# A hybrid decoder layer on eight cores: every second run of 512 tokens for each core, with one prefix tile beside each main tile

### What does this kernel compute?

```python
D_MODEL, SEQ, BATCH, DEC_BATCH, DEC_SEQ = 1024, 8192, 4, 128, 4    # D_FF = 2816, LRU_WIDTH = 512
def decoder_layer(x, ...):
    z = x @ w_in + b_in                          # columns: xr 512, gate 512, q 512, k 128, v 128
    xc = causal_conv([history, xr], conv_w)      # width 4, over the tokens
    r, i = sigmoid(xc @ w_a + b_a), sigmoid(xc @ w_x + b_x)      # block diagonal
    a = exp(-8 * r * softplus(-lru_lambda))
    h_t = a_t * h_{t-1} + sqrt(1 - a_t**2) * (i * xc)_t          # a scan over the whole sequence
    y_lru = gelu(gate) * h
    y_attn = windowed_attention(rope(q), rope(k), v, window=128) # a query sees 128 keys back
    mixed = [rms_norm(y_lru), rms_norm(y_attn)]
    h1 = layer_norm(ALPHA * x + mixed @ w_out + b_out)
    h2 = layer_norm(ALPHA * h1 + (silu(h1 @ w_gate) * (h1 @ w_up)) @ w_down)
    # besides h2: the last conv, LRU, key and value state of the prompt and of the decode rows
```

### What does the change do?

The two cores of a sequence now take alternate runs of 512 tokens. The 512 tokens before a main tile are its prefix tile (numbered PX + n), so the state passes from main tile n - 1 through prefix tile n to main tile n. The front keeps one prefix tile (T0) and M0: 4 units with 16 of the side steps; side steps 16 to 71 follow with no unit beside them. Each of the seven later main tiles gets a prefix tile of its own: its xr projection and a key/value projection of its last 128 tokens (in place of keys carried from the tile before) in the join, two of its convolutions in the join and two in the gate/up stretch, its gates and its four scans in the gate/up stretch. The convolutions of half the channel blocks of the seven moved prefix tiles go from TensorE (`conv_pe`) to VectorE. Some places are shared anew: the attention output lies in the weight buffer wgu, and the first weight loads of a tile wait for it to be read.

```diff
-NT_PRE = 8
 NT_MAIN = 8
-M0 = NT_PRE
-TEND = NT_PRE + NT_MAIN
+T0 = 7
+M0 = 8
+TEND = M0 + NT_MAIN
 SMP = -1
-NU = 2 * (NT_PRE + 1)
+PX = 100
+NU = 4
 
 
...
+JOIN = -1
+
+
+P_CONV, M_CONV = (JOIN, JOIN, 2, 9), (0, 1, 12, 14)
+P_CAST, M_CAST = (JOIN, JOIN, 3, 10), (1, 2, 13, 15)
+P_GATE, M_GATE = (1, 2, 5, 11), (3, 4, 15, 16)
+P_EXP, M_EXP = (2, 2, 11, 11), (4, 4, 16, 16)
+P_NEG, M_NEG = (3, 3, 13, 13), (5, 5, 17, 17)
+P_ROOT, M_ROOT = (6, 6, 14, 14), (6, 6, 18, 18)
+P_SCAN, M_SCAN = (7, 8, 15, 16), (10, 11, 21, 22)
+MIXL = (12, 13, 22, 23)
 SQ_ADD = (24, 25, 26)
 SUMS = ATT_AT + 8
...
-LN2_STAT = (2, 4, 5, 6)
-LN2_ROOT = 7
-LN2_MUL = (5, 7, 13, 14)
-LN2_ADD = (11, 11, 14, 16)
-Y_STORE = (15, 15, 18, 20)
-X_LOAD = (18, 19, 21, 21)
+LN2_STAT = (3, 4, 6, 6)
+LN2_ROOT = 14
+LN2_MUL = (15, 17, 18, 18)
+LN2_ADD = (19, 19, 20, 20)
+Y_STORE = (20, 20, 21, 21)
+X_LOAD = (7, 8, 9, 10)
+DN_AHEAD = 17
...
+        return None if T in (SMP, T0) else T0 if T == M0 else T - PX - 1 if is_pfx(T) else T + PX
+
     def slot_of(T, c):
-        return (smp_slot if T == SMP else main_slot if T > M0 else pre_slot)[c]
+        return (smp_slot if T == SMP else pfx_slot if is_pfx(T) else main_slot if T > M0 else m0_slot if T == M0 else t0_slot)[c]
+
+    def hist_of(T, c):
+        return hist[:, 1 if T == T0 or is_pfx(T) else 0, c, :]
 
     def sq_of(T, c):
 
-        if T > M0:
-            return slot_of(T, c).xc
-        return gates[c] if c < 2 and T != SMP else slot_of(T, c).y1
+        return slot_of(T, c).xc if T > M0 else slot_of(T, c).x0 if T == M0 else slot_of(T, c).y1
+
+    wgu_y = wgu[:, :, :, :, :].rearrange("p a b c d -> p (a b c d)").bitcast(F32)
 
     def yat_of(n, s):
...
@@ -569,40 +613,29 @@
                     att_qk(M0, it)
 
         def front():
-            front_xr(0, 0)
-            front_xr(0, 1)
+            front_xr(T0, 0)
+            front_xr(T0, 1)
             for u in range(NU):
                 if u == 1:
                     pe.wait_ge(*c_gate.all())
                 for h in range(2):
                     if u:
-                        lru_gates((u - 1) // 2, 2 * ((u - 1) % 2) + h)
+                        lru_gates(T0 + (u - 1) // 2, 2 * ((u - 1) % 2) + h)
                     side(4 * u + h)
                     if h == 0:
-                        conv_pe(u // 2, 2 * (u % 2) + 1)
-                    if u + 1 == NU:
-                        pe.wait_ge(*(l_v[M0, 3, "C3"] if h else l_a[M0, 2, "XE"]))
-                        proj_fm(M0, h, 512 + h * 128, gt_ps(M0, h), "GT")
+                        conv_pe(T0 + u // 2, 2 * (u % 2) + 1)
                 for h in range(2):
                     if u + 1 < NU:
-                        front_xr((u + 1) // 2, 2 * ((u + 1) % 2) + h)
-                if u + 2 == NU:
-                    for c in (2, 3):
-                        pe.wait_ge(*a_a[M0, 12 + c, "EXP"])
-                        proj_fm(M0, c, 512 + c * 128, gt_ps(M0, c), "GT")
+                        front_xr(T0 + (u + 1) // 2, 2 * ((u + 1) % 2) + h)
                 side(4 * u + 2)
                 side(4 * u + 3)
             lru_gates(M0, 2)
             lru_gates(M0, 3)
-
-            pe.wait_ge(*xt_lane(M0 + 1)[M0 + 1])
             for c in range(4):
-                pe.wait_ge(*(l_a[M0, c, "GE"] if c < 2 else l_a[M0, 3, "TI"]))
-                proj_fm(M0 + 1, c, c * 128, xr_ps(M0 + 1, c), "XR")
-            pe.wait_ge(*a_v[M0, 3, 1, "SCL"])
-            sum_sq(M0)
-            pe.wait_ge(*l_a[M0 + 1, 0, "XE"])
-            proj_fm(M0 + 1, 0, 512, gt_ps(M0 + 1, 0), "GT")
+                pe.wait_ge(*(l_a[M0, 2, "XE"], l_v[M0, 3, "C3"], l_a[M0, 3, "TR"], l_a[M0, 3, "TI"])[c])
+                proj_fm(M0, c, 512 + c * 128, gt_ps(M0, c), "GT")
+            for k in range(4 * NU, NSIDE):
+                side(k)
             for s in range(4):
                 mix_transposes(M0, s)
...
@@ -647,7 +680,9 @@
                 pe.wait_ge(*q_a[n, 2, "KTC"])
                 pe.wait_ge(*q_a[n, 3, "KTC"])
             for c in range(4):
-                if k == GATE[c]:
+                if k == P_GATE[c]:
+                    lru_gates(PX + n, c)
+                if k == M_GATE[c]:
                     lru_gates(n, c)
             if ATT_AT <= k < ATT_AT + 8:
...
@@ -780,33 +816,42 @@
                                  ident_b[0:nt, 0:nt])
             m.then_inc(*o_p.tick(n, s, "HT"))
 
-        def proj(n, before):
-
-            if before > M0:
-                pe.wait_ge(*xt_lane(n)[n])
-                for c in range(4):
-                    pe.wait_ge(*f_v[before - 1, 1, c, "DN"])
-                    proj_fm(n, c, c * 128, xr_ps(n, c), "XR")
-            for dh in range(2):
-                pe.wait_ge(*o_v[before, 2, dh, "H"])
+        def proj(n, last):
+
+            p = PX + n
+            pe.wait_ge(*xt_lane(p)[p])
+            for c in range(4):
+                if last > M0:
+                    pe.wait_ge(*f_v[last - 1, 1, c, "DN"])
+                else:
+                    pe.wait_ge(*(l_a[M0, c, "GE"] if c != 2 else l_v[M0, "RV"]))
+                proj_fm(p, c, c * 128, xr_ps(p, c), "XR")
+            pe.wait_ge(*o_v[last, 2, 1, "H"])
+            qkv_proj(p, 3, False)
+            pe.wait_ge(*xt_lane(n)[n])
+            for c in range(4):
+                pe.wait_ge(*l_a[p, c, "XE"])
+                proj_fm(n, c, c * 128, xr_ps(n, c), "XR")
+            pe.wait_ge(*o_v[last, 2, 0, "H"])
             qkv_proj(n, 0, True)
             for s in range(2):
-                h_transposes(before, s)
+                h_transposes(last, s)
             for c in range(4):
-                if before > M0 or c:
-                    pe.wait_ge(*l_a[n, c, "XE"])
-                    proj_fm(n, c, 512 + c * 128, gt_ps(n, c), "GT")
+                pe.wait_ge(*l_a[n, c, "XE"])
+                proj_fm(n, c, 512 + c * 128, gt_ps(n, c), "GT")
             for s in range(2):
-                pe.wait_ge(*o_a[before, s, "HTC"])
+                pe.wait_ge(*o_a[last, s, "HTC"])
             qkv_proj(n, 1, True)
             pe.wait_ge(*l_a[n, 0, "GE"])
             qk_transposes(n, 0, True)
-            h_transposes(before, 2)
+            qk_transposes(p, 3, False)
+            h_transposes(last, 2)
             pe.wait_ge(*q_v[n, 0, "BV"])
+            pe.wait_ge(*q_v[p, 3, "BV"])
             qkv_proj(n, 2, True)
             pe.wait_ge(*l_a[n, 1, "GE"])
             qk_transposes(n, 1, True)
-            h_transposes(before, 3)
+            h_transposes(last, 3)
             pe.wait_ge(*q_v[n, 1, "BV"])
             qkv_proj(n, 3, True)
 
...
 # ScalarE and VectorE, mix(n, k): both tables are gone through at each step
+            p = PX + n
+                if k == P_GATE[c]:
+                    gate_tanh(p, c)
+                if k == M_GATE[c]:
+                    gate_tanh(n, c)
...
+                if k == P_SCAN[c]:
+                    u_second(p, c)
+                    scan(p, c)
+                    carry(p, c)
                 if k == M_SCAN[c]:
...
 # VectorE, join
+                for c in range(2):
+                    if P_CONV[c] == JOIN:
+                        conv(PX + n + 1, c)
+                qkv(n + 1, 0, 1, True)
+                if n == M0:
+                    ve.memset(vaug[:, 0, :, 64:65], 1.0)
+                qkv(PX + n + 1, 3, 0, False)
+                for s in range(1, 4):
                     qkv(n + 1, s, s + 1, True)
...
 # VectorE, ffn_prod(T, f)
+            if not is_last(T):
+                if f == 10:
+                    ve.wait_ge(*l_v[PX + T + 1, 0, "HC"])
+                if f == 16:
+                    ve.wait_ge(*l_v[PX + T + 1, 3, "HC"])
...
 # GpSimd: order of the loads and casts
+        for i in range(1, 6):
+            gu_cast(i)
+        residual(M0)
+        xT_load(PX + M0 + 1)
+        xT_load(M0 + 1)
         gu_cast(6)
         gu_cast(7)
+        for i in range(4):
+            dn_cast(i)
...
 # SyncE, gu_load(T, f), f < 3
-                sp.wait_ge(*f_p[T - 1, 19 + (f - 1) % 3, "U"])
+                sp.wait_ge(*(a_v[T, 3, "SS"] if f == 2 else a_v[T, 2 * f + 1, "YN"]))
```

More of the change, by code:

```diff
@@ L284, in emit @@
     c_dn = [lane("c_dn%d" % i, 16) for i in range(4)]
-    d_xt = [lane("d_xt%d" % i, 16) for i in range(5)]
+    d_xt = [lane("d_xt%d" % i, 16) for i in range(4)]
     d_x = [lane("d_x%d" % s, 16) for s in range(4)]
@@ L956, in side @@
                 mix_copy(T, 0)
+            if k == Q_M0MIX:
+                ac.wait_ge(*o_p[T, 0, 1, "Y"])
+                for c in range(4):
+                    lru_mix(M0, c)
             if k == Q_LN_ROOT:
@@ L1000, in front @@
             for c in range(4):
-                lru_mix(M0, c)
-            xr_evac(M0 + 1, 0)
-            xr_evac(M0 + 1, 1)
+                gate_evac(M0, c)
+            for k in range(4 * NU, NSIDE):
+                side(k)
             rms_sqrt(M0)
-            xr_evac(M0 + 1, 2)
-            xr_evac(M0 + 1, 3)
             for s in range(4):
@@ L1053, in h_copy @@
```

(90 more changed lines are left out.)

325 lines of the change are left out of this document (176 added, 149 removed).

### Where does the old version spend its time?

How to read it: one execution, slowest core, us unless ns; L and a number is a source line. 1 busy time by engine, 2 the same in 40 slices (tenths; PEclk the granted TensorE clock), 3 DMA queues, 4 the chain that set the end, 5 groups by cost and what they waited for, 6 DMA issues and landing times.

```text
span 1757.3 us, 27199 instructions; the slowest of 8 cores (1733.0 to 1757.3 us)
## 1 busy us (share of the span) xinstructions
PE 1559.2 (89%) x8124; PEld 720.4 (41%) x8282; DVE 1157.1 (66%) x2196; ACT 864.8 (49%) x1471; POOL 116.5 (7%) x82
## 2 busy tenths in 40 slices
PE   4667776579999999999999999999999999988995
PEld 1333332234434444444454445444544454434532
DVE  2686787666647784786588658855886678564316
ACT  2787867836623662366236524742474167313200
POOL 2200002000110010002000200020002000200000
PEclk9788888789999999999999999999999999998998
DMA  9999992282543374237414750475056415622545
GB/s 142 166 144 122 116 120 75 34 163 79 184 140 70 101 224 138 59 125 229 128 40 138 241 122 29 143 242 127 25 173 214 110 37 169 217 76 82 170 138 186
DMA packets 96149, 230.26 MB, mean 131 GB/s; under 512 B 17060, under 2 KB 36644, under 8 KB 95272
## 3 DMA queue, kind: packets, MB, share of 16 engines
q1 hardware_dynamic: 66440, 186.59, 34.0%
q0 software_dynamic: 29568, 41.93, 19.2%
HBM read 252.64 MB, written 37.10 MB: 165 GB/s over the span
## 4 chain that ended last, share of the span: by engine, by line
PE 68%; issue 9%; DVE 9%; ACT 6%; DMA 5%; another core or an unknown queue 1%; DVEq 1%; ACTq 0%; SPq 0%; POOL 0%; POOLq 0%
PE ps L719 15%; PE ps L681 14%; PE ps L696 13%; PE ps L385 7%; PE ps L762 4%; PE ps L394 3%; PE ps L428 2%; DMA wgu<-wgu_b 2%; PE ps L620 2%; PE ps L744 1%; DMA wdn<-wdn_b 1%; DVE xh L1178 1%; PE ps L432 1%; DMA w_in_sb<-w_in 1%
## 5 line engine op out<-in xcount | busy, mean ns | idle before, releaser
L681 PE MATMUL ps<-h1T,wgu 128*128 128x512 bf16 x1383 | 336.5, 380 | 6.9 <-DMA wgu<-wgu_b 3.8
L696 PE MATMUL ps<-h1T,wgu 128*128 128x512 bf16 x1363 | 331.9, 379 | 2.2 <-DVE hidT L1520 0.8
L719 PE MATMUL ps<-wdn,hidT 128*128 128x512 bf16 x1197 | 280.9, 379 | 12.7 <-DVE xh L1178 7.9
L1520 DVE TENSOR_TENSOR hidT<-hs_sb,ps 128x512 bf16<-128x512 f32 x176 | 120.7, 686 | 172.2 <-PE ps L696 90.2
L681 PEld LDWEIGHTS ps<-h1T,wgu 128*128 128x128 bf16 x1408 | 137.1, 98 | 169.6 <-issue 13.0
L696 PEld LDWEIGHTS ps<-h1T,wgu 128*128 128x128 bf16 x1408 | 137.6, 98 | 165.1 <-issue 2.3
L719 PEld LDWEIGHTS ps<-wdn,hidT 128*128 128x128 bf16 x1232 | 114.2, 98 | 147.6 <-issue 26.9
L1178 DVE SCALAR_TENSOR_TENSOR xh<-xh,st,vrow_sb 128x1024 f32<-128x1024 f32 (+1 forms) x132 | 168.7, 1283 | 7.2 <-DVE st L1495 0.3
L1061 ACT ACTIVATE hs_sb<-ps 128x512 f32<-128x512 f32 x176 | 102.6, 593 | 120.6 <-PE ps L683 61.7
L1012 ACT ACTIVATE pg_sb<-ps 128x512 bf16<-128x512 f32 x128 | 69.5, 595 | 173.0 <-PE ps L620 172.9
L1702 POOL TENSOR_TENSOR xh<-xh,vrow_sb 128x1024 f32<-128x1024 f32 (+1 forms) x33 | 80.0, 2435 | 920.9 <-DMA xh<-xmain 920.6
(11 more groups left out here) (236 smaller groups left out, 2148.1 us busy)
## 6 DMA issues: line engine op xcount, KB each, us to landing
wgu<-wgu_b SPq DMA_DIRECT2D x176, 512.0 KB, 3.8
wdn<-wdn_b SPq DMA_DIRECT2D x198, 256.0 KB, 2.8
xh<-xmain SPq DMA_DIRECT2D x32, 512.0 KB, 7.4
yp<-xh SPq DMA_DIRECT2D x32, 512.0 KB, 6.3
wgu_b<-w_gu POOLq DMA_DIRECT2D x6, 1536.0 KB, 59.8
xh<-xpreT POOLq DMA_DIRECT2D x8, 1024.0 KB, 45.1
hidT<-xmainT POOLq DMA_DIRECT2D x8, 1024.0 KB, 11.8
vrow_sb<-vrow SPq DMA_DIRECT2D x1, 3204.0 KB, 24.5
```

Of the source, the lines that this page charges most:

```text
L681: m = pe.matmul(bG[:, :], wgu[:, sl, 0, k, :], h1T[:, k, :], start=k == 0, stop=k == 7)
L696: m = pe.matmul(bU[:, :], wgu[:, sl, 1, k, :], h1T[:, k, :], start=k == 0, stop=k == 7)
L719: m = pe.matmul(ps[s][:, :], hidT[:, f, s * 128:(s + 1) * 128], wdn[:, i % 4, f2, :], start=f == 0, stop=f == NF - 1)
L1520: ve.tensor_tensor(hidT[:, f, :], sg[:, f % 2, :], ps[(2 * f + 1) % 4][:, :], ALU.mult).then_inc(*f_v.tick(T, f, "HD"))
```

### What were the times without the change?

| what | value |
| --- | --- |
| time, median of 3 | 1749.69 us (1749.48 to 1813.0) |
| span of the profiled execution, slowest core | 1757.3 us (cores 1733.0 to 1757.3) |
| busy share PE, DVE, ACT, POOL | 89%, 66%, 49%, 7% |
| chain that ended last, by engine | PE 68%, issue 9%, DVE 9%, ACT 6%, DMA 5% |
| moved by DMA | 230.26 MB, mean 131 GB/s |

### What was predicted before the run?

No engine full in the front, its side steps a chain through three engines; then TensorE nearly always busy. 1750 - 115 (front) + 91 (seven tiles, 13 us each) = 1726 us, leaned to 1730 us, range 1695 to 1775.

### What happened to the run time?

Slower: a run takes 5.4% more time than it did.

| | before | after |
| --- | --- | --- |
| time, median of 4 | 1750.08 us | 1845.63 us (1841.39 to 1851.11) |
| ratio | | 1.0536, 95% interval 1.0512 to 1.056: slower |
| span of the profiled execution | 1757.3 us | 1842.3 us |
| busy share PE, DVE, ACT | 89%, 66%, 49% | 84%, 66%, 46% |
| first FFN matmul | 411.2 us | 291.0 us |

The ratio compares fast executions alone, without those in which the cores of one die ran longer at a lower clock, so it is not exactly the quotient of the two medians (1.0546).

A forecast was written before the change was run, and what follows sets the result against it.

The forecast's parts named there:

- The front: Stretch before the first FFN: 14 of 18 units go, side steps 16 to 71 stay; saves about 115 us.
- The first FFN: First main tile's FFN: starts near 300 us, not 415.8 us, with the 17 us input tile wait gone.
- The side steps: Front, side steps 16 to 71 alone: 2.3 us each, 56 steps in about 130 us from 92 us on.
- the norms, out_proj and join: Front, with the side steps before the first FFN: about 75 us, 8 us of them new projections.
- The new work of TensorE: Seven later main tiles: 32 projection matmuls, 6.9 us; with gates and key/value projection about 9.6 us a tile.
- The stalls: Gate/up steps: VectorE 73 of 76 us, ScalarE about 65; TensorE sometimes waits for products, 3 us a tile.
- The way to the other side: VectorE's full gate/up stretch stalls TensorE 10 us a tile or more, side steps need 3 us: 1810 us.

### Why was the prediction wrong?

The prediction was 1730 us in a range of 1695 to 1775 us, from 115 us saved in the front and 91 us added to seven main tiles (13 us each). The kernel took 1845.63 us. The front gave what was forecast. The main cause of the miss is TensorE waiting in the periods of the main tiles: with its waits and the lower clock that follows them, a middle period grew by 28 us and not by 13. The first FFN, which found its weights late, added another 15 us once.

**The front: right in sum, its parts less so.** Four units with the side steps running on alone were to bring the first FFN to about 300 us. It started at 291.0 us in place of 411.2 us (the prediction read 415.8 us in the chain for this). The side steps were to take 130 us from 92 us on; they took 139 us, and 29 us of these were VectorE standing for a rotation table of 240 KB, with TensorE behind it. That table was issued at 113.7 us and took 58 us to land, in a stretch where GpSimd's software queue, which carries the casts, held 73.1% of the DMA engines' time. Without that wait the steps took 2.0 us each, less than the 2.3 us assumed, and the norms, out_proj and join behind them took 60 us and not 75. That these differences nearly cancel is luck.

**The first FFN: missed.** I gave its start no price in DMA traffic. The first three weight loads had landed by then; the next were issued from 294.7 us on, while the casts of the down weights, issued at 214 to 216 us, were still in flight (medians to landing 107.2 and 95.9 us). A load of 512 KB, 3.8 us elsewhere, took up to 34 us, and so the chain that ended last has one stretch of 34 us:

```profile
299.51 33.96 DMA wgu<-wgu_b
```

TensorE itself stood 26.7 us for these loads, and the first period was 213.7 us, 15 us more than a middle one. With the casts issued at 177 us in place of 213 us the wait went and the first period was 192.4 us, but the input tile behind the casts came late, TensorE waited 32.4 us for it, and the kernel was slower still (1.0619 times the kernel before, where the changed kernel has 1.0536). What a shorter front needs in casts does not shrink with its compute.

**The new work of TensorE: right.** 9.6 us a tile were predicted. TensorE's busy time in the join grew from 40.5 to 48.5 us at a clock of 1.00 in both kernels, and eight gate matmuls at 0.216 us add 1.7 us: 9.7 us. (By the row that the prediction names, 63 in 13.9 us, its 32 projection matmuls are 7.1 us and not 6.9 us, a slip of 0.2 us.)

**The stalls: this step failed, and decides the outcome.** I put 3 us a tile on TensorE waiting in the gate/up steps, because VectorE and ScalarE would be at 73 and 65 of 76 us, and nothing on its clock. The fill was near the truth (74.5 and 66.6 us; the steps had 80 us before, not 76, as the window read began 5.5 us late), but the waits that I drew from it were far too short. A middle period went from 170.4 to 198.4 us, 28 us and not 13. In one middle period of each kernel, read by stretch, TensorE's idle time grew by 10.7 us in the gate/up steps and by 11.9 us in all. On core 1, whose trace has every matmul record, the mean of five periods went from 166.9 to 182.0 us busy and from 2.9 to 16.3 us idle. So 13 us of the 28 are waits, and the other 15 us are 9.7 us of new work and some 5 us of a lower clock: granted 0.96 in 97.0 us and 0.97 in 52.3 us, (0.04 x 97.0) + (0.03 x 52.3) = 5.4 us, where it had been 1.00 throughout.

What makes the idle time is not how full VectorE is. With VectorE's prefix work on 8 columns in place of 512 it had 15 us less to do in a period, and the period stayed at 198.3 us. I looked at the engine with the highest fill, while one of the two long waits in those steps was behind ScalarE (the other, 4.0 us, was on a weight load): a block of four exp between two table loads, 5.5 us, and silu and tanh behind it, so that a tanh whose PSUM banks TensorE needs began 7.1 us after the first table load. TensorE waited 3.5 us for it. With ScalarE's tanh, exp and square roots of the prefix tiles on 8 columns, 8.3 us less for it in a tile, this wait was 1.7 us, a period 193.7 us, and the ratio to the kernel before fell from 1.0536 to 1.0339. Moving the block one step later with all work kept removed the wait of 3.5 us, brought late silu instead, and made the kernel slower (1.0582).

The Trainium skill (ScalarE: Activation LUTs, What ACT_TABLE_LOAD costs) gives a load 1283 ns plus a drain of about 1380 ns. This trace agrees on the load (1.28 us) and shows no drain: the last exp before a load ended at 721.43 us, the load began at 721.44 us and the silu at 722.74 us.

The second part is the placement of what the change moved to make room: the layer norm of the tile before to steps 15 to 20, the stores of y behind it in SyncE's queue ahead of weight loads, and GpSimd's additions of the residual into the down steps, where the attention runs. Putting these back was worth 18 us (ratio 1.0435) with the prefix work full and 38 us with the prefix work of VectorE and ScalarE on 8 columns. The waits are in series on in-order queues, so taking one away mostly exposes the next: issuing the stores and the first down loads behind the last gate/up load, and nothing else, turned a 4.0 us wait on wgu into a 3.7 us wait for a product.

Only both together, placement back and both engines' prefix work on 8 columns, brought the kernel to 1.0103 and a period to 188.2 us, 76 us a run below the changed kernel; no run has the placement back with one engine's work light alone. Thus of the 28 us a tile 10 us are this pair, in shares that depend on the order in which they are taken away, and 9.7 us are TensorE's new work. Some 8 us stay open: in that last run TensorE still idles 10.1 us a period, 6 us more than before the change (4.3 us, core 6 in both), and its granted clock is 0.99. It waits there for a mask, for a tanh and for a product, and no run isolates that.

**The way to the other side** was named in part: "stalls TensorE by 10 us a tile or more", at 1810 us. The size of the stalls was near that, but not their cause: it blamed VectorE's full stretch, and with VectorE relieved they stayed. Its other condition, 3 us for a side step, did not come (2.0 us), and the lower clock and the first FFN were not in it.

### What carries over to other kernels?

When work of an idle stretch is moved beside a stage whose TensorE is 98% busy, do not price it by the fill of the busiest engine alone: here 15 us less a tile on VectorE changed nothing, and 8 us less on ScalarE gave 4.6 us a tile, 34 us in all. Look on each in-order queue for the longest block that it puts ahead of one needed instruction, table loads included, and for what stands behind that block, as moving it by a step gained nothing. A wait of some 3 us can be paid twice, in idle time and in a lower clock behind it. And a front that is shortened in compute still has to bring in the same weights; look at what is in flight when the next stage begins.

### What did the runs show of the hardware?

The clock. In the kernel before the granted clock was 1.00 through a middle period whose longest wait of TensorE was 1.1 us. In the changed kernel a wait of 3.52 us was followed by eight matmuls in 3.11 us and not 1.89 us, and the granted clock was 0.50 from 725.1 to 728.4 us: the lower of the two levels, 1.2 GHz, held for some microseconds before 2.4 GHz came back. With ScalarE's prefix work on 8 columns the wait at this place was 1.72 us, and the eight matmuls behind it took 1.89 us. In the run with the placement put back and both engines' prefix work on 8 columns, two neighbouring periods with the same work differ in clock, and by 1.5 us in idle time (window, then length and PE busy time; the clock is the third number from the end):

```profile
882.60:1072.70 190.10, 179.14 (x918) 82.78 (x934) 130.40 (x265) 94.27 (x170) 12.48 (x6) 0.98 0.47 126
1072.70:1258.40 185.70, 176.24 (x917) 82.03 (x933) 127.87 (x265) 94.40 (x170) 11.82 (x6) 1.00 0.46 129
```

The same work took 2.9 us less of busy time at clock 1.00, and the period was 4.4 us shorter.

GpSimd's additions and VectorE's masks. In the changed kernel three additions ran on GpSimd from 818.48 to 826.35 us. Two mask multiplications of VectorE, 0.43 us each elsewhere, took 2.23 and 2.57 us there:

```profile
819.41 4.72 DVE L1647 TENSOR_TENSOR pg_sb<-pg_sb,maskp_sb 128x512 bf16<-128x512 bf16 x2 [0.26 <-ACT pg_sb L1069]
```

and the additions themselves:

```profile
818.48 7.87 POOL L1817 TENSOR_TENSOR xh<-xh,vrow_sb 128x1024 f32<-128x1024 f32 x3 [1.42 <-DMA xh<-xmain]
```

The Trainium skill (SBUF — State Buffer, Who interferes with whom, and Summary: rules for kernel authors) says that a VectorE instruction with two SBUF inputs contends with a GpSimd instruction that reads SBUF, and that the one issued second is blocked until the first has finished. The trace agrees: both masks began after an addition, at 819.41 and 821.57 us, and each ended 0.3 us after it, the additions at 821.36 and 823.86 us, the masks at 821.65 and 824.14 us. With the loads of x put back, most of the additions fell into the gate/up steps, no mask of that run took more than 0.43 us, and the down steps shortened from 52.3 to 49.6 us. The layer norm and the stores were put back with them, so this gain is not shown to be the masks' alone.
